# Seven block products for eight in the up projection, with the MLP in eight chunks of 1024 features

## What was changed

The first up tile (512 features, all tokens) stays as it was. In the other 15, the 1,024 prompt tokens go in blocks: a pair of 128-feature blocks by two halves of 512 tokens, with the 2048 inputs in two halves, is computed by seven products of eight 512-wide matmuls (the form of Winograd, 15 sums). VectorE makes the four sums of tokens once (`dve_S`), four sums of weights for each of the 30 pairs (`dve_T`), and three sums of products for each pair; three copies and a relu for each pair, out of PSUM, are on ScalarE. The ninth block goes on its own (`pe_up9`), with tokens as rows, and is transposed back on TensorE. The MLP goes in eight chunks of 1024 features, so each group of down has 8 matmuls and there are 288 additions to `h`, over four PSUM banks. In the last chunk the order of down, and the split of the final norm's scaling between VectorE and ScalarE, change as well.

```diff
+        AM = alloc("AM", [128, 8, 1152], BF16, at=offs["ATc"])
+        SA = [alloc("SA%d" % i, [128, 8, 512], BF16, at=offs["QT"] + i * 8192) for i in range(2)]
+        SA += [alloc("SA2", [128, 8, 512], BF16, at=offs["gbc"])]
+        TB = [alloc("TB%d" % i, [128, 8, 128], BF16, at=offs["xnb0"] + i * 2048) for i in range(4)]
+        U1 = alloc("U1", [128, 512], F32, at=offs["xnb2b"])
+        U2 = alloc("U2", [128, 512], F32, at=offs["xnb2b"] + 2048)
+        o9 = alloc("o9", [128, 512], BF16, at=offs["masks"] + 4096)
+        r9 = alloc("r9", [128, 512], F32, at=offs["sqscr0"])
...
+        for s_ in range(NCH):
+            wlast += [(s_um, 12) if (s_, i) == (0, 0) else (s_pp, 7 * (4 * s_ + 2 * i)) for i in range(2)]
+            wlast += [(s_dm, 18 * (2 * s_ + i + 1)) for i in range(2)]
+        DOWN = [(u, b) for b in (9, 1, 2, 3, 4, 5, 6, 7, 8) for u in (0, 1)] + \
+            [(u, b) for b in range(1, 10) for u in (2, 3)]
+        DB = (6, 7, 2, 5)
+        ABANK, CBANK, BBANK = (0, 3), (1, 4), (2, 5)
+        def pair(s_, ft, j):
+            return 4 * s_ + 2 * ft + j - 2
+        def xtile(s_, ft):
+            return 2 * s_ + ft - 1
+        def quad(k, i, j, half_):
+            return W[k][:, 8 * i:8 * i + 8, 256 * j + 128 * half_:256 * j + 128 * half_ + 128]
+        A11, A12 = xT2[:, 0:8, 0:512], xT2[:, 8:16, 0:512]
+        A21, A22 = xT2[:, 0:8, 512:1024], xT2[:, 8:16, 512:1024]
...
+        def pe_up(e, n):
+            fc, tg = UPORDER[n]
+            wwait(e, T_MLP)
+            e.wait_ge(s_evd, evd_after(9 + 3 * (tg + 1)))
+            e.wait_ge(s_eva, eva_after(9 + 3 * (tg + 1)))
             if n >= 4:
                 e.wait_ge(s_ur, n - 3)
             else:
                 e.wait_ge(s_oh, 72)
             for kc in range(16):
...
+                ins = e.matmul(PB[n % 4][:, 0:384], W[T_MLP % 2][:, kc, fc * 128:(fc + 1) * 128],
                                xT2[:, kc, tg * 384:(tg + 1) * 384], start=(kc == 0), stop=(kc == 15))
             ins.then_inc(s_um, 1)
...
+        def pe_up9(e, s_, ft):
+            wwait(e, T_MLP + 4 * s_ + ft)
+            if xtile(s_, ft) >= 1:
+                e.wait_ge(s_xr, xtile(s_, ft))
+            if s_ >= 1:
+                e.wait_ge(s_dh, 36 * s_ - 3)
+            for kc in range(16):
+                ins = e.matmul(PB[6][:], xT2[:, kc, 1024:1152], W[(T_MLP + ft) % 2][:, kc, :],
+                               start=(kc == 0), stop=(kc == 15))
+            ins.then_inc(s_xm, 1)
+        def pe_tr9(e, s_, ft):
+            e.wait_ge(s_xq, xtile(s_, ft) + 1)
+            if xtile(s_, ft) >= 1:
+                e.wait_ge(s_xe, xtile(s_, ft))
+            if s_ >= 1:
+                e.wait_ge(s_dh, 36 * s_ - 2)
+            for c in range(4):
+                ins = e.transpose(pbf(7)[:, c, :], o9[:, c * 128:(c + 1) * 128], ident[:])
+            ins.then_inc(s_xt, 1)
+        def pe_product(e, bank, wt, act, first, last):
+            for kc in range(8):
+                ins = e.matmul(PB[bank][:], wt[:, kc, :], act[:, kc, :], start=(first and kc == 0), stop=(kc == 7), skip_group_check=True)
+            ins.then_inc(s_pp, 1)
+        def pe_pair(e, s_, ft, j):
+            g, k = pair(s_, ft, j), (T_MLP + ft) % 2
+            a, c, b = ABANK[g % 2], CBANK[g % 2], BBANK[g % 2]
+            if g >= 2:
+                e.wait_ge(s_r21, g - 1)
+            else:
+                e.wait_ge(s_ur, 12)
                 e.wait_ge(s_evd, evd_after(18))
                 e.wait_ge(s_eva, eva_after(18))
...
+            pe_product(e, a, quad(k, 0, 0, j), A11, True, False)
+            e.wait_ge(s_T[0], g + 1)
+            e.wait_ge(s_S[0], 2)
+            if g >= 2:
+                e.wait_ge(s_t12, g - 1)
+            pe_product(e, c, TB[0], SA[0], True, False)
+            if j == 0:
+                pe_tr9(e, s_, ft)
+            e.wait_ge(s_T[1], g + 1)
+            e.wait_ge(s_S[1], 2)
+            e.wait_ge(s_r1, g + 1)
+            pe_product(e, a, TB[1], SA[1], False, False)
+            e.wait_ge(s_S[2], 2)
+            e.wait_ge(s_q5, g + 1)
+            pe_product(e, c, quad(k, 1, 1, j), SA[2], False, True)
+            e.wait_ge(s_T[2], g + 1)
+            e.wait_ge(s_S[3], 2)
+            e.wait_ge(s_r2, g + 1)
+            pe_product(e, a, TB[2], A21, False, False)
+            if g >= 2:
+                e.wait_ge(s_t11, g - 1)
+            if s_ >= 1:
+                e.wait_ge(s_dh, 36 * s_)
+            pe_product(e, b, quad(k, 1, 0, j), A12, True, True)
+            e.wait_ge(s_T[3], g + 1)
+            e.wait_ge(s_t22, g + 1)
+            pe_product(e, a, TB[3], A22, False, True)
+        def pe_down(e, s_, i):
+            dg, b = DOWN[i]
+            n = 36 * s_ + i
+            tile = T_MLP + 4 * s_ + 2 + i // 18
+            last = pair(s_, 1, 1) + 1
+            wwait(e, tile)
+            if i == 0:
+                e.wait_ge(s_xe, xtile(s_, 1) + 1)
+                if s_ == 0:
+                    e.wait_ge(s_ua, 12)
+            elif i == 2:
+                e.wait_ge(s_c11, last)
+                e.wait_ge(s_c12, last)
+            elif i == 10:
+                e.wait_ge(s_c22, last)
+                e.wait_ge(s_c21, last)
+            if i >= 4:
+                e.wait_ge(s_dh, n - 3)
+            elif i == 0:
+                e.wait_ge(s_xr, xtile(s_, 1) + 1)
+            elif i >= 2:
+                e.wait_ge(s_t11, last)
+            Wt = W[tile % 2][:].rearrange("p (c u) n -> p c (u n)", u=2)
+            for c in range(8):
+                ins = e.matmul(PB[DB[i % 4]][:], AM[:, c, (b - 1) * 128:b * 128],
+                               Wt[:, c, (dg % 2) * 512:(dg % 2) * 512 + 512], start=(c == 0), stop=(c == 7))
             ins.then_inc(s_dm, 1)
         def pe_program(e):
@@ -671,15 +794,18 @@
                 dg, b = OUT[i]
                 if i >= 54 and dg == 3 and b >= 3:
                     pe_norm_tr(e, 10 + b - 3, xnb_b[(b - 2) % 3])
...
+            for q in range(12):
+                pe_up(e, q)
+                if q in (1, 2):
+                    pe_norm_tr(e, 16 + q, xnb_b[(7 + q) % 3])
+            for s_ in range(NCH):
+                for ft in range(2):
+                    if s_ > 0 or ft > 0:
+                        pe_up9(e, s_, ft)
+                        for j in range(2):
+                            pe_pair(e, s_, ft, j)
+                for i in range(36):
+                    pe_down(e, s_, i)
...
+        def act_relu9(e, s_, ft):
+            u = xtile(s_, ft)
+            e.wait_ge(s_xm, u + 1)
+            if u >= 1:
+                e.wait_ge(s_xq, u)
+            e.activation(out=r9[:], in_=PB[6][:], func=AF.Relu).then_inc(s_xr, 1)
+        def act_pair(e, s_, ft, j):
+            g = pair(s_, ft, j)
+            a, c = PB[ABANK[g % 2]], PB[CBANK[g % 2]]
+            e.wait_ge(s_pp, 7 * g + 1)
+            if g >= 1:
+                e.wait_ge(s_c11, g)
+            e.activation(out=U1[:], in_=a[:], func=AF.Copy).then_inc(s_r1, 1)
+            e.wait_ge(s_pp, 7 * g + 2)
+            if g >= 1:
+                e.wait_ge(s_c22, g)
+            else:
+                e.wait_ge(s_ua, 12)
+            e.activation(out=Q5[:], in_=c[:], func=AF.Copy).then_inc(s_q5, 1)
+            if j == 0:
+                e.wait_ge(s_xt, xtile(s_, ft) + 1)
+                if s_ > 0:
+                    e.wait_ge(s_dm, 36 * s_)
+                e.activation(out=AM[:, 4 * ft:4 * ft + 4, 1024:1152], in_=pbf(7), func=AF.Copy).then_inc(s_xe, 1)
+            e.wait_ge(s_pp, 7 * g + 3)
+            if g >= 1:
+                e.wait_ge(s_c12, g)
+            e.activation(out=U2[:], in_=a[:], func=AF.Copy).then_inc(s_r2, 1)
+            e.wait_ge(s_pp, 7 * g + 7)
+            if g >= 1:
+                e.wait_ge(s_c21, g)
+            e.activation(out=R21[:], in_=a[:], func=AF.Relu).then_inc(s_r21, 1)
+        def act_scale(e, b):
+            e.wait_ge(s_rc, 19 + b)
+            e.wait_ge(s_hg, 18)
+            e.activation(out=h[:, 0, b - 1, :], in_=h[:, 0, b - 1, :], func=AF.Copy,
+                         scale=stat[:, 41 + 2 * b:42 + 2 * b]).then_inc(s_hl, 1)
...
+        def dve_S(e, which, half_):
+            r = slice(4 * half_, 4 * half_ + 4)
+            if which == 0:
+                if half_ == 0:
+                    e.wait_ge(s_evd, evd_after(17))
+                    e.wait_ge(s_eva, eva_after(17))
+                ins = e.tensor_tensor(out=SA[0][:, r, :], in0=A21[:, r, :], in1=A22[:, r, :], op=ALU.add)
+            elif which == 1:
+                e.wait_ge(s_S[0], half_ + 1)
+                ins = e.tensor_tensor(out=SA[1][:, r, :], in0=SA[0][:, r, :], in1=A11[:, r, :], op=ALU.subtract)
+            elif which == 2:
+                e.wait_ge(s_S[1], half_ + 1)
+                ins = e.tensor_tensor(out=SA[2][:, r, :], in0=A12[:, r, :], in1=SA[1][:, r, :], op=ALU.subtract)
+            else:
+                e.wait_ge(s_um, 12)
```

(194 more changed lines are left out.)

15 lines of the change are left out of this document (removed).

## What the kernel has to compute

```python
def sq_relu_mlp(h, g, w_up, w_down):
    a = jax.nn.relu(jnp.einsum('btd,df->btf', rms_norm(h, g), w_up))
    return jnp.einsum('btf,fd->btd', a * a, w_down)

def reference(...):
    ...
    q, k, v, u = mixer_inputs(hp, norm_mix[l], w_in[l])
    attn = swa_prompt(q, k, v, attn_sinks[l])
    conv = conv_branch(u_hist, w_dw[l], b_dw[l], conv_ln_g[l], conv_ln_b[l])
    hp = hp + merge_groups(attn, conv, w_out[l])
    hp = hp + sq_relu_mlp(hp, norm_mlp[l], w_up[l], w_down[l])
    ...
    y_prompt = rms_norm(hp, norm_final)[:, N_META:]
```

## The kernel as it stood

| | before |
|---|---|
| time, median of 3 (us) | 1545.11 (1543.26 to 1545.59) |
| time of the profiled execution, slowest core's span (us) | 1544.5 |
| spans of the 8 cores (us) | 1534.5 to 1544.5 |
| busy, share of the span: PE / DVE / ACT / POOL | 96% / 36% / 21% / 6% |
| chain of waits: PE / DVE / DMA / issue / ACT | 90% / 3% / 3% / 2% / 1% |
| weight tiles of the MLP: number, KB read for each, median us to landing | 32, 2048, 17.5 (up) and 15.6 (down) |

### Its profile

The page is one execution under the profiler, slowest core; times in us unless marked ns, Lnnn a source line. Parts: engine busy times, 40 slices in busy tenths (PEclk is TensorE's granted clock), DMA queues, the critical chain, the costliest instruction groups (busy, mean ns, idle before and its releaser), DMA issues.

```text
span 1544.5 us, 24767 instructions; the slowest of 8 cores (1534.5 to 1544.5 us)
## 1 busy us (share of the span) xinstructions
PE 1489.7 (96%) x9180; PEld 784.5 (51%) x9180; DVE 548.4 (36%) x1134; ACT 328.9 (21%) x751; POOL 94.5 (6%) x94
## 2 busy tenths in 40 slices
PE   6999989898999899999999999999999999999997
PEld 3544545554444466644456654446664445665443
DVE  5622677675574722221122221122222112222116
ACT  4623222221544521100011110001110001111222
POOL 0100000000000000000000000000000000000360
PEclk9999999999999999999999999999999999999999
DMA  9896475565845246537533453346433543364336
GB/s 300 170 130 65 82 107 101 99 118 132 261 86 87 33 71 132 106 55 145 84 56 55 74 91 55 55 63 93 64 55 62 92 65 56 57 93 71 55 55 245
DMA packets 112293, 149.61 MB, mean 97 GB/s; under 512 B 4273, under 2 KB 92081, under 8 KB 109777
## 3 DMA queue, kind: packets, MB, share of 16 engines
q0 software_dynamic: 92432, 91.85, 41.0%
q1 hardware_dynamic: 19474, 55.65, 11.5%
q10 hardware_dynamic: 272, 0.52, 0.1%
HBM read 215.61 MB, written 15.99 MB: 150 GB/s over the span
## 4 chain that ended last, share of the span: by engine, by line
PE 90%; DVE 3%; DMA 3%; issue 2%; SPq 2%; ACT 1%; DVEq 0%; ACTq 0%
PE pb L617 32%; PE pb L634 32%; PE pb L600 7%; PE pb L390 6%; PE pb L432 4%; PE pb L444 4%; DMA xs<-xin 2%; SPq L1323 1%; DMA MT<-UT 1%; PE pb L470 1%; PE pb L373 1%; PE sc L373 0%; PE sc L470 0%; PE pb L508 0%; PE sc L488 0%
## 5 line engine op out<-in xcount | busy, mean ns | idle before, releaser
L617 PE MATMUL pb<-xT,W 128*128 128x384 bf16 x3072 | 500.2, 326 | 0.2 <-issue 0.2
L634 PE MATMUL pb<-W,AT 128*128 128x512 bf16 x2304 | 497.9, 379 | 0.0
L617 PEld LDWEIGHTS pb<-xT,W 128*128 128x128 bf16 x3072 | 300.4, 98 | 198.9 <-issue 0.4
L634 PEld LDWEIGHTS pb<-W,AT 128*128 128x128 bf16 x2304 | 225.4, 98 | 271.4
L859 ACT ACTIVATE rtmp<-pb 128x384 f32<-128x384 f32 x192 | 94.5, 492 | 774.4 <-PE pb L617 774.4
L1227 DVE TENSOR_TENSOR AT<-rtmp 128x384 bf16<-128x384 f32 x192 | 107.2, 558 | 391.5 <-ACT rtmp L859 391.5
L1238 DVE TENSOR_TENSOR h<-h,pb 128x512 f32<-128x512 f32 x144 | 99.0, 688 | 379.0 <-PE pb L634 379.0
L390 PE MATMUL pb<-W,xT 128*128 128x512 bf16 x416 | 95.7, 384 | 0.0
L432 PE MATMUL pb<-xT,W 128*128 128x384 bf16 (+1 forms) x384 | 73.1, 347 | 0.9 <-ACT QT L742 0.9
L700 ACT ACTIVATE sqscr<-h 128x512 bf16<-128x512 f32 x72 | 45.5, 632 | 120.1 <-DVE h L1238 89.1
L444 PE MATMUL pb<-xT,W 128*128 128x384 bf16 (+1 forms) x384 | 68.2, 331 | 0.0
(11 more groups left out here) (147 smaller groups left out, 829.8 us busy)
## 6 DMA issues: line engine op xcount, KB each, us to landing
W<-w_up POOLq DMA_DIRECT2D x16, 2048.0 KB, 17.5
W<-w_down POOLq DMA_DIRECT2D x16, 2048.0 KB, 15.6
MT<-UT SPq DMA_DIRECT2D x128, 104.0 KB, 2.6
xs<-xin SPq DMA_DIRECT2D x10, 1024.0 KB, 9.5
W<-w_in POOLq DMA_DIRECT2D x8, 1024.0 KB, 20.1
W<-w_out POOLq DMA_DIRECT2D x4, 2048.0 KB, 16.4
y<-h SPq DMA_DIRECT2D x8, 1024.0 KB, 4.5
h<-xin SPq DMA_DIRECT2D x3, 2304.0 KB, 16.0
```

Of the source, the lines that this page charges most:

```text
L617: ins = e.matmul(PB[n % 4][:, 0:384], W[tile % 2][:, kc, fc * 128:(fc + 1) * 128], xT2[:, kc, tg * 384:(tg + 1) * 384], start=(kc == 0), s ...
L634: ins = e.matmul(PB[6 + k][:], AT[:, c, (b - 1) * 128:b * 128], W[tile % 2][:, c, :], start=(c == 0), stop=(c == 15))
```

## Timing with the edit

The kernel now needs 3.0% less time.

| | before | after |
|---|---|---|
| time, median (us) | 1544.18 (1541.34 to 1545.59, 4 runs) | 1497.26 (1496.82 to 1497.83, 4 runs) |
| ratio after to before, 95% interval | | 0.970 (0.9685 to 0.9715) |
| span of the profiled execution's slowest core (us) | 1544.5 | 1494.9 |
| first matmul of up to end of the last of down, on every core (us) | 998.43 | 948.18 |
| from there to the end of the span, median of 8 cores (us) | 11.8 | 15.7 |

A forecast was written before the change was run, and what follows sets the result against it. The prediction took TensorE to bound the MLP, without idle time in up or down. From 1545.1 us it took 54.0 for up's matmuls, added 3.2 for transposes and 2 for stalls and tail: 1496 us, range 1489 to 1511.

The forecast's parts named there:

- TensorE bounds the MLP, at 0.163 and 0.216 us for a matmul: Up and down: TensorE has no idle time at clock 1.00; 0.163 us a matmul at 384 columns, 0.216 at 512.
- The terms of the sum: MLP: 54.0 us less from up's matmuls, 3.2 us back for 60 transposes of 128 columns.
- Up's new count of matmuls, each at the pace of its width, is the whole gain: Up: 192 matmuls of 384 columns and 1,920 of 512 take 446.2 us for 500.2, 54.0 less; down keeps 2,304.
- VectorE's sums stay beside TensorE: Pairs: about 7.8 us of VectorE work against TensorE's 12.1; in down 0.69 us added per group of 1.73.
- The waits inside a pair are over in time: Inside a pair: a bank's copy on ScalarE, some 0.66 us, ends behind a single other product of 1.73 us.
- The rival: Inside a pair: TensorE, ScalarE, VectorE chains late, 1.8 us stall in each of 30, about 1548 us; chance of slower 0.05.
- 2 us for small stalls at the start of the pairs and for a fuller tail: Start of the pairs and end of the kernel: an allowance of 2 us in all, added to the forecast time.
- The sum: Whole kernel: 1545.1 - 54.0 + 3.2 + 2 = 1496 us.
- the terms forecast for the MLP: MLP: up's matmuls 446.2 us, down's unchanged 2,304 matmuls 497.9 us, transposes 3.2 us.

## Review

### Why the prediction held, and what it missed

**The main cause.** The kernel is faster because TensorE, which never waits in the MLP, makes seven products where the plain way makes eight: 240 matmuls of 512 columns fewer, 0.216 us each. With the eighth product put back into each pair and all else as in the changed kernel, the stretch from the first matmul of up to the end of the last of down grew from 948.18 to 999.97 us. That is 51.79 us, and 240 x 0.2158 = 51.8.

**TensorE bounds the MLP, at 0.163 and 0.216 us for a matmul.** Right. The granted clock stayed at full speed in the MLP, and the stretch went from 998.43 to 948.18 us. The terms of the sum, 54.0 us off and 3.2 back for the transposes, make 50.8; measured were 50.25 (51.8 for the eighth products left out, 1.8 for the wider matmuls, less 3.3 for the transposes).

**Up's new count of matmuls, each at the pace of its width, is the whole gain.** Right. With the eight chunks, the separate ninth block and the four banks kept, and the prompt tokens computed plainly, the stretch was 999.98 us, 1.55 us longer than before the change. That is the 3.3 us of the transposes (four of them put 0.22 us between two products, 15 times), less 1.8 us: 2880 matmuls of 384 columns took 467.9 us, and the 2160 of 512 that do the same work take 466.1.

**VectorE's sums stay beside TensorE.** Right, and by a wide margin. The sums of 1024 bf16 elements took 0.687 us (0.69 estimated, from a copy). The Trainium skill, "VectorE: DVE Perf Modes", section on the perf-mode tier table, gives `tensor_tensor` in bf16 out of SBUF two results a cycle, 1224 ns at 2048 elements; the trace agrees, with 1.22 us for the sums of tokens of that size. The prompt tokens computed plainly, without any sums, took 999.98 us, and the same number of matmuls with all the sums 999.97. With the weights' sums made twice, 82 us more of VectorE's time, the stretch grew by 0.7 us on five cores. On the other three, where VectorE waited for a weight tile, it grew by 1.3 to 5.8 us.

**The waits inside a pair are over in time.** Right. ScalarE's copy took 0.60 us (0.66 estimated) and, in the pair read from the trace, was done 0.8 us before the product that needed it; TensorE had no wait in the pairs of the changed kernel. The rival, 1.8 us of stall in each pair and 1548 us, did not happen.

**2 us for small stalls at the start of the pairs and for a fuller tail (the end of the kernel behind the last matmul).** This is the term that was mis-sized, and its first half was wrong. The pairs started without stalls, and the whole cost was at the end: the stretch behind the last matmul grew from 11.8 to 15.7 us (medians of 8 cores), 3.9 us. The cause was not in the forecast at all. The new order of down puts GpSimd's products by the final gain next to VectorE's scaling by the norm; there the scaling of 1024 elements takes 1.76 us for 0.75. One token block then costs VectorE 3.9 us (from one sum of squares, at 1469.91, to the next, at 1473.84), while TensorE delivers one every 3.45, and VectorE falls behind. With GpSimd's products cut to 8 columns the scaling took 0.75 us and 3.4 of the 3.9 us went away. So the step that failed is this term: 0 us for stalls and 3.9 for the tail, where 2 stood for both.

The Trainium skill, "SBUF — State Buffer", section "Who interferes with whom", says that GpSimd and VectorE share one pair of SBUF ports, that a `tensor_scalar` in a two-port mode takes it exclusively, and that the later of the two waits fully. The trace agrees: the scaling that starts at 1468.23, during a GpSimd product (1467.83 to 1469.44), takes 1.01 us more than the one with no product beside it, and ends 0.55 us behind the product, as do the other four.

**The sum.** 50.25 us less in the MLP and 3.9 more behind it make 46.3; the medians differ by 46.9. The forecast of 1496 us was 1.3 us low. The part of the tail not allowed for (3.9 us against 2) and the 0.55 us by which the gain was overrated make 2.4; 0.9 of it is offset by the median of before, 1544.2 with a fourth run where the sum started from 1545.1, and the rest lies within the spread of what comes ahead of the MLP, which starts at 524 to 535 us depending on the core. That the forecast came so close is in part luck, as these errors partly offset each other.

### What to carry to other kernels

Where one engine has no idle time over a long stretch, count its instructions and multiply by the pace in the trace: the terms forecast for the MLP, 446.2 + 497.9 + 3.2 = 947.3 us, met a stretch of 948.2. Work moved to a half-idle engine was free here, as each handover fitted into the gap that the busy engine leaves: one product of 1.73 us for about 0.9 us of copy and signals. Look at the ends of the kernel separately, since there the roles turn round: VectorE, with room in the middle, was the one that came last at the end, and what was moved beside it (GpSimd's products) made it slower.

### What the runs showed that was not expected

- VectorE's scaling of 128x1024 in f32 takes 0.75 us alone and 1.76 us beside a GpSimd product of 128x512 in f32. A group's mean (1378 ns) hides this: it mixes the two. The GpSimd product took 1.26 us alone and 1.60 where it began 0.3 us into VectorE's product by the gain (0.75 us), which comes just ahead of the scaling; where it began 0.2 us before that product's end it took 1.33.
- Making weight sums ahead on VectorE moves the deadline of the weight's transfer forward. Up's second tile of a chunk is asked for when down ends, and its first sum stands in VectorE's order a whole pair before TensorE needs the tile. With the gain products cut, core 3 once waited for such a transfer:

```profile
775.55 1.14 POOL L1535 DMA_DIRECT2D W<-w_up  x1 [29.93 <-PE sc L757]
...
800.72 0.69 DVE L1365 TENSOR_TENSOR TB<-W 128x1024 bf16<-128x1024 bf16 x1 [7.80 <-DMA W<-w_up]
...
804.48 2.49 PE L692 MATMUL pb<-xT,TB 128*128 128x512 bf16 x8 [3.35 <-DVE Q L1397]
```

  The transfer was asked for at 775.55 us and VectorE was ready for it at 792.9, only 17.4 us later. It landed after 25.0 us, VectorE stood for 7.8 us, the additions of the pair in progress stood behind it, and TensorE waited 3.35 us. Then TensorE was slow for a while: its granted clock, 1.00 before, stood at 0.5 (1.2 GHz) from 805.6 us for 3.4 us, and its matmuls started 0.43 us apart for 0.216. The mean granted clock, the first number behind POOL's, was 0.66 in these 5 us:

```profile
804.00:809.00 5.00, 4.52 (x14) 1.78 (x15) 4.10 (x7) 0.60 (x1) 0.87 (x1) 0.66 0.01 2
```

  The late tile cost that core 5.2 us in all, a third of it by the clock: here a wait of TensorE cost more than itself. Transfers as slow as this one are not rare: up's tiles took 14.5 to 27.6 us over the eight cores of the kernel before, where TensorE had no wait in the MLP, and 13.5 to 19.9 in the changed kernel's profile. There TensorE had none either, but on core 2 VectorE already waited four times for a tile, for up to 2.1 us. So the margin is thin. What makes a transfer slow was not tried.
- TensorE's pace was 0.2158 us for a matmul of 512 columns, each with its own weight load, in the MLP of all kernels here. The Trainium skill, "TensorE: Matmul & The Clock Gate", section "Back-to-back issue gap", gives some 216 ns for such a matmul alone, and 131 ns sustained for a stream of weight loads and matmuls. The trace agrees with the first and not with the second, and the measurement decides.
